# Diagonal state layer: order of scans and low parts, shorter sample steps, earlier weight splits, GELU moved into the loop

**Profiler page.** The page is one execution under the profiler, slowest core; times in us unless marked ns, Lnnn a source line. Parts: engine busy times, 40 slices in busy tenths (PEclk is TensorE's granted clock), DMA queues, the critical chain, the costliest instruction groups (busy, mean ns, idle before and its releaser), DMA issues. The chain is left out here.

```text
span 2146.2 us, 48842 instructions
## 1 busy us (share of the span) xinstructions
PE 1898.0 (88%) x17676; PEld 1620.5 (76%) x17676; DVE 1669.7 (78%) x3261; ACT 1271.0 (59%) x2613; POOL 584.7 (27%) x475
## 2 busy tenths in 40 slices
PE   1253789899999999999988799999999999999998
PEld 0242667788888888888866656677888898888887
DVE  8879658978889788889844644788788997887896
ACT  3532468756565565656588454886665655556554
POOL 6474047600000022213257400773000000221240
PEclk7555899999999999999999957999999999999999
DMA  2000434555555588889854204345555566888894
GB/s 87 6 1 2 133 108 148 162 184 177 175 177 205 167 295 297 300 279 329 298 205 148 67 3 167 120 156 176 178 176 176 173 209 214 302 296 283 306 332 167
DMA packets 107550, 396.30 MB, mean 185 GB/s; under 512 B 12976, under 2 KB 12976, under 8 KB 107056
## 3 DMA queue, kind: packets, MB, share of 16 engines
q1 hardware_dynamic: 88416, 318.37, 43.1%
q0 software_dynamic: 19024, 76.59, 11.6%
HBM read 388.72 MB, written 6.19 MB: 184 GB/s over the span
## 5 line engine op out<-in xcount | busy, mean ns | idle before, releaser
L229 ACT ACTIVATE wsp<-ring 128x512 f16<-128x512 f32 x1200 | 750.9, 629 | 624.6 <-PE ps L292 612.7
L290 PE MATMUL ps<-hs,wsp 128*128 128x256 f16 (+1 forms) x2752 | 766.5, 279 | 67.4 <-POOL wsp L240 31.0
L291 PE MATMUL ps<-hs,wsp 128*128 128x256 f16 (+1 forms) x2752 | 766.3, 278 | 0.0
L292 PE MATMUL ps<-hs,wsp 128*128 128x256 f16 (+1 forms) x2752 | 766.0, 278 | 0.0
L290 PE MATMUL ps<-hT,wsp 128*128 128x256 f16 x2048 | 559.1, 273 | 6.3 <-DVE hT L1735 6.3
L292 PE MATMUL ps<-hT,wsp 128*128 128x256 f16 x2048 | 559.0, 273 | 0.0
L291 PE MATMUL ps<-hT,wsp 128*128 128x256 f16 x2048 | 559.0, 273 | 0.0
L242 DVE SCALAR_TENSOR_TENSOR wsp<-ring,wsp 128x512 f16<-128x512 f32 x560 | 374.5, 689 | 134.4 <-ACT wsp L229 132.6
L290 PEld LDWEIGHTS ps<-hs,wsp 128*128 128x128 f16 x2752 | 270.7, 98 | 126.4 <-POOL wsp L240 33.0
L249 DVE SCALAR_TENSOR_TENSOR wsp<-ring,wsp 128x1024 f16<-128x1024 f32 x216 | 264.2, 1224 | 102.8 <-ACT wsp L229 98.8
L240 POOL TENSOR_TENSOR wsp<-ring,wsp 128x512 f16<-128x512 f32 x208 | 272.3, 1329 | 175.3 <-ACT wsp L229 174.1
(11 more groups left out here) (294 smaller groups left out, 2041.9 us busy)
## 6 DMA issues: line engine op xcount, KB each, us to landing
ring<-in_v SPq DMA_DIRECT2D x256, 512.0 KB, 5.8
ring<-in_ub SPq DMA_DIRECT2D x216, 512.0 KB, 3.8
ring<-in_ua SPq DMA_DIRECT2D x40, 512.0 KB, 4.0
ring<-in_wq SPq DMA_DIRECT2D x32, 512.0 KB, 3.6
ring<-in_win SPq DMA_DIRECT2D x32, 512.0 KB, 3.7
ring<-in_glu SPq DMA_DIRECT2D x16, 512.0 KB, 3.7
big<-in_hgs POOLq DMA_DIRECT2D x1, 4096.0 KB, 13.0
ring<-in_wout SPq DMA_DIRECT2D x8, 512.0 KB, 4.4
```

Of the source, the lines that this page charges most:

```text
L229: nc.scalar.activation(wsp[:, k % 2, 0, cols], ring[:, k, cols], ACT.Copy, scale=scale).then_inc(hi_ready, 1)
L290: nc.tensor.matmul(out, w_hi, hi, start=start, stop=False, **kw)
L291: nc.tensor.matmul(out, w_hi, lo, start=False, stop=False, **kw)
L292: return nc.tensor.matmul(out, w_lo, hi, start=False, stop=stop, **kw)
```

**Old kernel.**

| | us |
|---|---|
| median of three runs | 2148.07 |
| the profiled execution, its own time | 2148.27 |
| its span in the trace | 2146.2 |
| table of powers done (last GpSimd sum ends) | 91.14 |
| first `mul_in` | 96.29 |
| scans of successive duos start, in mid-loop | 106.12, 112.22, 118.32, 124.41, 130.53 |
| scans start, with sample steps in the loop | 167.13, 174.95, ..., 193.51, 201.00 |
| last three sample steps, VectorE | 210.63 to 218.18 |
| low parts of the first two `glu` blocks, VectorE (4 instructions) | 220.44 to 222.93 |
| output of the sample tokens (VectorE, L998) | 222.85 to 223.27 |
| first matmul of the `glu` projection | 228.32 |

**Computes.**

```python
bu_re = jnp.einsum('blgh,gph->lbgp', u, bb_re)            # and bu_im
acr, aci, sr, si = lax.associative_scan(_complex_affine_combine, (a_re, a_im, bu_re, bu_im), axis=0)
st_re = sr + acr * s0r - aci * s0i                        # sample tokens start from s0
st_im = si + acr * s0i + aci * s0r
y = (jnp.einsum('lbgp,ghp->blgh', st_re, c_re) - jnp.einsum('lbgp,ghp->blgh', st_im, c_im) + d * u)
y = jax.nn.gelu(y.reshape(nb, L, D_MODEL), approximate=False)
z = y @ w_glu
out = z[..., :D_MODEL] * jax.nn.sigmoid(z[..., D_MODEL:])
```

**Modification.** The last level of the table gives GpSimd and ScalarE 12 pairs instead of 14 (`AG` 6) and VectorE the other 20. The fp16 split of the first two `glu` blocks moves from behind the sample steps to the stretch around the end of the table. TensorE no longer waits for `k0` before the first `b_products`. In each turn of the loop `scan_out(d - 1)` comes before `x_lo(d - 2)`. A sample step has five instructions instead of eight, on both complex parts at once. GELU of the prompt tokens goes chunk by chunk into the loop on ScalarE, and only that of the sample tokens stays behind the sample output.

```diff
@@ -558,7 +558,7 @@
 
 
         HQ = PAIRS // 2
-        AG = 7
+        AG = 6
         AQ = 2 * AG
         NARROW, WIDE, LEVELS = 4, 6, 7
 
@@ -566,7 +566,7 @@
             return 4 * (lev - NARROW)
 
         def tab_add_before(lev):
-            return 2 * (min(lev, WIDE) - NARROW) + 6 * max(lev - WIDE, 0)
+            return 2 * (min(lev, WIDE) - NARROW) + 4 * max(lev - WIDE, 0)
 
         def table_sums(eng, q, w, done):
 
@@ -607,6 +607,8 @@
                         for ins in products(q, w):
                             ins.then_inc(s5_tab_mul, 1)
                     v.wait_ge(s5_tab_mul, tab_mul_before(lev + 1))
+                    if lev >= WIDE:
+                        q = slice(AQ, PAIRS)
                     table_sums(nc.vector, q, w, lambda ins: ins.then_inc(s5_tab_addv, 1))
                 if lev < LEVELS - 1:
 
@@ -649,7 +651,6 @@
                 if lev < WIDE:
                     table_sums(nc.gpsimd, slice(0, HQ), w, done)
                 else:
-                    table_sums(nc.gpsimd, slice(AQ, HQ), w, done)
                     for n in range(2):
                         g.wait_ge(s5_tab_act, 2 * (AQ * (lev - WIDE) + AG * (n + 1)))
                         table_sums(nc.gpsimd, slice(AG * n, AG * n + AG), w, done)
@@ -719,6 +720,8 @@
             act.wait_ge(s5_tr, 9)
             nc.scalar.activation(k0[:, 0].rearrange("p c m -> p (c m)"), ps[:, 3, 0:KC * 32], ACT.Copy,
                                  scale=1.0 / SC).then_inc(s5_act, 1)
+            for k in range(2):
+                split_hi(act, "glu", 0, k)
             s5_table_act(act)
             table_done(act)
             for n in range(4):
@@ -846,10 +849,11 @@
                             start=False, stop=False, skip_group_check=True))
                 mm.then_inc(s5_cs, 1)
             pe.wait_ge(s5_act, ACT_BT)
-            pe.wait_ge(s5_dve, DVE_K0)
-            pe.wait_ge(s5_pool, POOL_ZX)
             for d in range(DUOS):
                 b_products(d)
+                if d == 3:
+                    pe.wait_ge(s5_dve, DVE_K0)
+                    pe.wait_ge(s5_pool, POOL_ZX)
                 if d >= 3:
                     c_products(d - 3)
             for d in range(DUOS - 3, DUOS):
@@ -881,15 +885,19 @@
                                          ACT.Copy, scale=PR["dtu"][:, p:p + 1]).then_inc(s5_smp, 1)
                 if d >= 2:
                     x_hi(d - 2)
+                if d >= 7 and d % 2:
+                    s5_gelu_act(act, (d - 7) // 2)
             x_hi(DUOS - 2)
             x_hi(DUOS - 1)
 
         def s5_pairs_dve(v, cnt):
-            table_done(v)
             k0_lo_dve(v)
             v.wait_ge(s5_dve, DVE_K0)
             for c in range(2):
                 nc.vector.memset(ps[:, 2 + c, 0:TP], 0.0).then_inc(s5_yp, 1)
+            for k in range(2):
+                split_lo(v, "glu", 0, k)
+            table_done(v)
 
             def mul_in(d):
                 v.wait_ge(s5_smp, 4 * d + 4)
@@ -933,10 +941,10 @@
                     nc.vector.memset(ps[:, 2 + c % 2, 0:TP], 0.0).then_inc(s5_yp, 1)
             for d in range(DUOS):
                 mul_in(d)
+                if d:
+                    scan_out(d - 1)
                 if d >= 2:
                     x_lo(d - 2)
-                if d:
-                    scan_out(d - 1)
                 if d >= 5 and d % 2:
                     y_prompt((d - 5) // 2)
                 if d >= 12:
@@ -963,16 +971,14 @@
                 v.wait_ge(s5_s0, 16)
             else:
                 v.wait_ge(s5_rec, 8 * half + 2 * s)
-            arb, aib = (PR[n][:, q, None].to_broadcast([P, HQ, NB]) for n in ("ar", "ai"))
-            prev = [s0[:, r, q] if s == 0 else smp[:, r, :, :, s - 1] for r in range(2)]
-            cnt.add(tt(sa[0][:, 0, q], arb, prev[0], ALU.mult))
-            cnt.add(tt(sa[0][:, 1, q], arb, prev[1], ALU.mult))
-            cnt.add(tt(sa[1][:, 0, q], aib, prev[1], ALU.mult))
-            cnt.link(tt(sa[1][:, 1, q], aib, prev[0], ALU.mult))
-            cnt.add(tt(sa[0][:, 0, q], sa[0][:, 0, q], sa[1][:, 0, q], ALU.subtract))
-            cnt.link(tt(sa[0][:, 1, q], sa[0][:, 1, q], sa[1][:, 1, q], ALU.add))
-            for r in range(2):
-                tt(smp[:, r, :, :, s], smp[:, r, :, :, s], sa[0][:, r, q], ALU.add).then_inc(s5_rec, 1)
+            arb, aib = (PR[n][:, None, q, None].to_broadcast([P, 2, HQ, NB]) for n in ("ar", "ai"))
+            prev = s0[:, :, q] if s == 0 else smp[:, :, :, :, s - 1]
+            now, (ta, tb) = smp[:, :, :, :, s], (t[:, :, q] for t in sa)
+            cnt.add(tt(ta, arb, prev, ALU.mult))
+            cnt.link(tt(tb, aib, prev, ALU.mult))
+            cnt.link(tt(ta, ta, now, ALU.add))
+            for r, op in enumerate((ALU.subtract, ALU.add)):
+                tt(now[:, r], ta[:, r], tb[:, 1 - r], op).then_inc(s5_rec, 1)
 
         def sample_half(a, half):
             return a[:, :, HQ * half:HQ * half + HQ, :]
@@ -991,8 +997,6 @@
                     low(0)
                     y_prompt_of(v, KC - 1)
             low(1)
-            for k in range(2):
-                split_lo(v, "glu", 0, k)
             v.wait_ge(s5_tr, 10)
             y = hT[:, :, TP:T]
             nc.vector.scalar_tensor_tensor(out=y, in0=ps[:, 7, 0:KC * TS].rearrange("p (c t) -> p c t", c=KC),
@@ -1016,21 +1020,21 @@
                                               start=(m == 0), stop=(m == 5))
             mm.then_inc(s5_tr, 1)
 
+        def s5_gelu_act(act, c):
+            act.wait_ge(s5_yp, y_done(c))
+            nc.scalar.activation(hT[:, c, 0:TP], hT[:, c, 0:TP], ACT.Gelu).then_inc(s5_g, 1)
+
         def s5_out_act(act):
+            s5_gelu_act(act, KC - 3)
             for half in range(2):
                 act.wait_ge(s5_rec, 8 * half + 8)
                 nc.scalar.activation(sample_half(smh[:, 0], half), sample_half(SM, half), ACT.Copy,
                                      scale=SC).then_inc(s5_sh, 1)
-                if half == 0:
-                    for k in range(2):
-                        split_hi(act, "glu", 0, k)
-            act.wait_ge(s5_act, ACT_DU)
+                s5_gelu_act(act, KC - 2 + half)
             act.wait_ge(s5_yd, 1)
+            nc.scalar.activation(hT[:, :, TP:T], hT[:, :, TP:T], ACT.Gelu).then_inc(s5_g, 1)
+            act.wait_ge(s5_g, KC + 1)
             for c in range(KC):
-                act.wait_ge(s5_yp, y_done(c))
-                nc.scalar.activation(hT[:, c, :], hT[:, c, :], ACT.Gelu).then_inc(s5_g, 1)
-            for c in range(KC):
-                act.wait_ge(s5_g, c + 1)
                 high_part(c).then_inc(hs_hi, 1)
```

**Effect.** New time over old: 0.9966, so close to no change.

The kernel took 2140.31 us (median of six runs, 2138.94 to 2143.76) against 2148.11 us for the kernel before (six runs, 2147.36 to 2151.85): a ratio of 0.9966, 95% interval 0.9956 to 0.9976, so 7.8 us or 0.36% faster.

The account below looks back on a forecast made before the run. VectorE and GpSimd were taken to bound the kernel together where the change acts, TensorE the rest. The terms -4.1 - 1.7 - 1.5 + 0.3 + 1.0 gave -6.0 us, so 2142.0 us, range 2137.0 to 2146.5.

Parts of the forecast that it names:

- the order of scan and low part: In the loop, scan ahead of low part shortens no turn, since the same work shares the same access; 1 us charged.
- the sample steps: Five instructions instead of eight: 2.1 us a step, not 2.53; 1.7 us gained behind the loop, 1.5 us in it.
- the earlier sample output: Behind the loop, with the weight split gone, the sample output comes about 0.5 us earlier.
- GpSimd running dry: In the loop, prompt output and next input product between low part and scan may leave GpSimd idle; 1 us charged.
- the prediction's rival: GpSimd dry 0.8 us in each of sixteen turns, weights' low parts delaying the table: 2155 us; chance of slower 0.06.
- GELU and its table load off the path: Behind the loop, the 1.28 us load and seven eighths of GELU's 2.77 us leave the path; ScalarE has room in the loop.
- Weight splits and the table: Split gone behind the loop: sample output about 0.5 us earlier; the table's new share moves its end by +0.3 us.
- TensorE's earlier first products: Ahead of the loop, TensorE's earlier start is worth nothing: the first input product waits for ScalarE, behind the table.

**Why the prediction was right and where it failed.**

The main cause of the gain is a shorter path to the first matmul of the gated projection, which starts 7.23 us earlier; TensorE bounds what follows (the lead is still 7.32 us at 1042.90 us), and the median fell by 7.8 us. In six further kernels the median moved as far as this matmul did, to within 0.4 us. Five single changes, each measured in a kernel of its own, account for the 7.23 us. Putting the scan behind the low part again moves that matmul back by 2.70 us; putting all of GELU behind the sample output by 2.18; one wait taken out of the kernel before brings it 1.35 us forward; sample steps in eight instructions again move it back by 0.94; early weight splits are worth 0.09. The sum is 7.26 us.

The forecast was 6.0 us against 7.8 measured. That the two lie this close is in part luck, because errors cancel: the order of scan and low part was put 3.7 us too low and the sample steps 2.3 us too high. One sum is off by itself: table load, seven eighths of GELU and the earlier sample output, 1.28, 2.42 and 0.5 us, make 4.2 and not 4.1.

- **The order of scan and low part: said to be worth nothing, charged 1 us; it gives 2.70.** This is the step that failed. The prediction added up the operations of VectorE and GpSimd, found that they fill the 6.10 us of a turn, and took that as a floor. That they do not overlap is right: GpSimd's multiply ends 1.1 us behind VectorE's product in every kernel traced. The Trainium skill ("SBUF — State Buffer", section "Who interferes with whom") says that a VectorE instruction with two SBUF inputs contends with a GpSimd instruction that reads SBUF, and that one with at most one SBUF input, outside its two-port modes, does not; the traces agree, since the input products, which take one operand from PSUM, take 1.27 us for two while GpSimd adds and 1.28 while it idles. But the lengths that were added up change with the order. With the new order the product is already waiting when the access comes free and takes 0.55 us from its predecessor's end, not 0.72, and GpSimd's adds take 1.12 and 1.06, not 1.34 and 1.22. So an even turn is 5.61 us. That a start of its own passes while an operation waits is a reading; the runs show the lengths. From one scan's end to the next, the ten turns ahead of the sample steps give 1.85 of the 2.70 us and the first three turns with sample steps 0.54. The rest is an exchange at the two ends of the loop: one low part, which waits for GpSimd and ScalarE, leaves the stretch in front of the second scan (1.82 us gained), and one stands in front of the last scan instead (1.50 us lost).
- **GpSimd running dry: right, and near the 1 us charged for it.** In the four odd turns ahead of the sample steps it idles 0.92 to 0.93 us while VectorE makes the prompt output. These turns take 6.38 us instead of 6.10, together 1.1 us more; the prediction's rival had GpSimd run dry in all sixteen. With the prompt output moved ahead of the low part every turn from the second scan to the twelfth takes 5.61 us, and the projection starts another 3.05 us earlier. In the turns with sample steps GpSimd idles 3.1 to 3.5 us, ahead of its input add or, in the last, its multiply, but it idled 2.9 to 3.3 us there in the kernel before too.
- **GELU and its table load off the path: 3.7 us forecast, 3.53 measured** (2.18 and 1.35). The size was right; the reason was half wrong. The load does not need GELU in the loop to leave the path: in the kernel before with one wait removed, the load runs at 219.26 instead of 223.34, and with that wait gone and GELU put back into one block it stays off the path. Whether GELU in the loop, with the wait kept, would take it off as well, no run shows.
- **Sample steps: 3.2 us forecast, 0.94 measured.** This term was mis-sized. Behind the loop a step went from 2.53 to 2.45 us, not to 2.1: a product over 256 elements takes 0.61 us where one over 128 took 0.38, and the two that stand for four start 0.53 and 0.64 us apart instead of four times 0.30. The estimate came to 0.14 us for each of the three instructions saved; a whole step saved between 0.06 and 0.16 us.
- **Weight splits and the table: 0.5 us gained and 0.3 lost forecast, 0.72 and 0.63 measured.** The 0.3 us were charged to the new share of the pairs, and nothing to the early splits; it is the splits that cost. VectorE's low parts stand against GpSimd's last sum of the table, which takes 1.62 us with them and 0.99 without. The new share costs nothing that shows: with the splits back, ScalarE finds the table done at 91.05 instead of 91.17 in the kernel before, and the first scan starts at 99.01 against 98.96.
- **TensorE's earlier first products: worth nothing, as said.** The first input product waits for ScalarE in both kernels (96.29 and 96.97 us).

**What to carry to other kernels.**

When two engines take turns at one access, a sum of durations taken from one order is no floor for another: measure from the end of one to the end of the next, and order each program so that the operations of the two engines alternate and every one is issued before it can run. Work that does not need the shared access, such as an operation with an operand in PSUM, belongs where the other engine holds it, not in front of what the other engine waits for. And read the first and the last turn of a pipeline apart from the steady ones, and set them against each other: the 1.82 us gained in the first turn here were mostly lost again in the last (1.50 us), and the lasting gain came from the turns between.

**What the runs showed of the hardware.**

The place of ScalarE's table load in the program hangs on small things: one redundant wait ahead of GELU put the load of 1.28 us behind all waits and cost 1.35 us at the projection. In the loop of the kernel after the load costs its own length and no more, as the timeline of ScalarE shows:

```profile
134.38 0.19 ACT L875 ACTIVATE big<-big 128x4 f32<-128x4 f32 x1
134.59 1.28 ACT L1025 ACT_TABLE_LOAD   x1
135.88 0.42 ACT L1025 ACTIVATE hT<-hT 128x256 f32<-128x256 f32 x1
```

It starts 0.02 us behind the copy that ends at 134.57, and GELU starts 0.01 us behind it. The Trainium skill ("ScalarE: Activation LUTs", section "What ACT_TABLE_LOAD costs") states about 1283 ns for the load and a drain of about 1380 ns for every switch to a different set; the load agrees, and no drain is seen here, although ScalarE was busy up to it; the measurement decides.
